# Forms of a mixture-of-experts stage: tested in another order, by a kind made on VectorE, and up to 96 tokens in four column tiles throughout

## What was changed

The forms stand in the order 96, 128, 64, 256. VectorE makes a kind from each count (0 for 65 to 96 tokens, 1 for 97 to 128, 2 for up to 64, 3 for more), and Tensor engine loads and tests the kind. In the 96 form the last step is cut into column tiles as well (twelve products of 128 columns a block), and all down projections become twelve products of 256 columns on four tiles. The last quarter of the output columns then lies on partitions 96 to 127, so ScalarE and VectorE copy it to partitions 0 to 95 of a fifth part of `y`, and the scatter has a second matmul for two of its eight parts; two more gated copies of `pick_out` select which of the two counts.

```diff
-        M.count = sb("count", [1, NE + 1], mybir.dt.int32)
+        M.kind = sb("kind", [1, NE + 1], mybir.dt.int32)
+        M.form = sb("form", [P, 2, NE])
...
-                    mm = pe.matmul(K.ps[0:1, 3, 2 * NE:3 * NE + 1], K.a("ones")[:, 0:1], M.member[:, r, :],
+                    mm = pe.matmul(K.ps[:, 3, 2 * NE:3 * NE + 1], K.a("ones"), M.member[:, r, :],
...
-                dve.tensor_copy(M.count[:], K.ps[0:1, 3, 2 * NE:3 * NE + 1])
+                dve.tensor_copy(kind[:, 3, :], K.ps[0:1, 3, 2 * NE:3 * NE + 1])
+                dve.tensor_scalar(M.form[:, 0, :], K.ps[:, 3, 2 * NE:3 * NE], 96.5, None, ALU.is_gt)
+                dve.tensor_scalar(M.form[:, 1, :], K.ps[:, 3, 2 * NE:3 * NE], 96.5, None, ALU.is_lt)
                 dve.tensor_copy(M.rank[:, :, 0:NE], K.ps[:, 3, 0:NT * NE].rearrange("p (t e) -> p t e", t=NT))\
                     .then_inc(s("rank"), 1)
+                dve.wait_ge(s("rank"), 1)
+                number = kind[:, 3, :]
+                dve.tensor_scalar(kind[:, 0, :], number, 64.0, 2.0, ALU.is_le, ALU.mult)
+                dve.tensor_scalar(kind[:, 1, :], number, 128.0, 2.0, ALU.is_gt, ALU.mult)
+                link(dve.tensor_scalar(kind[:, 2, :], number, 96.0, None, ALU.is_gt))
+                link(dve.tensor_tensor(kind[:, 0, :], kind[:, 0, :], kind[:, 1, :], ALU.add))
+                dve.tensor_tensor(M.kind[:], kind[:, 0, :], kind[:, 2, :], ALU.add)
...
-        pick_out = sb("pick_out", [P, 3, L])
+        pick_out = sb("pick_out", [P, 5, L])
         xg = sb("xg", [P, KT, L])
-        y = sb("y", [P, 4, 512])
+        y = sb("y", [P, 5, 512])
...
-                            elif N == 96 and w_ == 1024:
+                            elif N == 96:
+                                cw = w_ // 4
                                 for i in range(12):
                                     c, t = i // 3, i % 3
-                                    r, j = i // 4, i % 4
-                                    mm = pe.matmul(K.ps[32 * j:32 * j + 32, 4 + r // 2, (r % 2) * 256:(r % 2 + 1) * 256],
-                                                   xg[:, k, 32 * t:32 * t + 32], w[:, kk, 256 * c:256 * (c + 1)],
-                                                   start=(first and r % 2 == 0), stop=last, skip_group_check=True)
+                                    j, a = i % 4, i // 4 * cw
+                                    mm = pe.matmul(K.ps[32 * j:32 * j + 32, 4 + a // 512, a % 512:a % 512 + cw],
+                                                   xg[:, k, 32 * t:32 * t + 32], w[:, kk, cw * c:cw * (c + 1)],
+                                                   start=(first and a % 512 == 0), stop=last, skip_group_check=True)
...
-                        elif N == 96 and w_ == 1024:
-                            starts = [q * P for q in range(6)]
+                        elif N == 96:
+                            starts = [q * P for q in range(3 * w_ // 4 // P)]
...
                                     took(mm)
-                            elif N == 96 and w_ == 1024:
-                                for half in range(2):
-                                    for t in range(3):
-                                        i = q // 2 * 3 + t
-                                        c0 = i // 4 * 256 + q % 2 * P + i % 4 * 32
-                                        mm = pe.matmul(K.ps[32 * t:32 * t + 32, half, :], src[:, 0, c0:c0 + 32],
-                                                       w[:, q % CT, half * 512:(half + 1) * 512], start=first, stop=last,
-                                                       skip_group_check=True)
+                            elif N == 96:
+                                per = nq // 4
+                                for r in range(3):
+                                    for j in range(4):
+                                        t, c = (j, r) if j < 3 else (r, 3)
+                                        i = q // per * 3 + t
+                                        c0 = (i // 4 * per + q % per) * P + i % 4 * 32
+                                        mm = pe.matmul(K.ps[32 * j:32 * j + 32, r // 2, (r % 2) * 256:(r % 2 + 1) * 256],
+                                                       src[:, 0, c0:c0 + 32], w[:, q % CT, c * 256:(c + 1) * 256],
+                                                       start=(first and r % 2 == 0), stop=last, skip_group_check=True)
...
+                        elif tiles == 1 and f >= 6:
+                            pe.matmul(K.ps[:, f % 4, 0:L], y[:, 1, f % 4 * P:(f % 4 + 1) * P], pick_out[:, 3, :],
+                                      start=True, stop=False)
+                            mm = pe.matmul(K.ps[:, f % 4, 0:L], y[0:96, 4, (f - 6) * P:(f - 5) * P], pick_out[0:96, 4, :],
+                                           start=False, stop=True)
...
-                def by_count(tokens, step, sizes):
+                def by_kind(kind, step, sizes):
+
                     if len(sizes) == 1:
-                        step(sizes[0])
+                        step(sizes[0][1])
                         return
-                    with pe.If(tokens < sizes[0] + 1):
-                        step(sizes[0])
+                    with pe.If(kind < sizes[0][0] + 1):
+                        step(sizes[0][1])
                     with pe.Else():
-                        by_count(tokens, step, sizes[1:])
+                        by_kind(kind, step, sizes[1:])
 
                 pe.wait_ge(s("pick_in"), 1)
                 gather(0, L)
                 with pe.Fori(0, NE) as e:
-                    tokens = pe.value_load(M.count[0:1, bass.ds(e, 1)], min_val=0, max_val=L)
-                    by_count(tokens, lambda N: expert(e, N), EXPERT_SIZES)
+                    kind = pe.value_load(M.kind[0:1, bass.ds(e, 1)], min_val=0, max_val=3)
+                    by_kind(kind, lambda N: expert(e, N), list(enumerate(EXPERT_KINDS)))
                     pe.wait_ge(s("pick_in"), e + 2)
                     pe.wait_ge(s("evB"), e * NS + NS)
-                    next_tokens = pe.value_load(M.count[0:1, bass.ds(e + 1, 1)], min_val=0, max_val=L)
-                    by_count(next_tokens, lambda N: gather(e + 1, N, m0 + PER - 1), [P, L])
+                    next_kind = pe.value_load(M.kind[0:1, bass.ds(e + 1, 1)], min_val=0, max_val=3)
+                    by_kind(next_kind, lambda N: gather(e + 1, N, m0 + PER - 1), [(2, P), (3, L)])
                     pe.wait_ge(s("y_act"), e * 2 + 2)
                     pe.wait_ge(s("y_dve"), e * 2 + 2)
                     pe.wait_ge(s("pick_out"), e + 1)
-                    by_count(tokens, lambda N: scatter(e, N), [N for N in EXPERT_SIZES if N != 96])
+                    by_kind(kind, lambda N: scatter(e, N), [(1, P), (2, 64), (3, L)])
...
-                    for b in (0, 2):
-                        act.activation(y[:, b, :], K.ps[:, b, :], ACT.Copy).then_inc(s("y_act"), 1)
+                    act.activation(y[:, 0, :], K.ps[:, 0, :], ACT.Copy).then_inc(s("y_act"), 1)
+                    for t in range(2):
+                        act.activation(y[32 * t:32 * t + 32, 4, 0:256], K.ps[96:128, 0, 256 * t:256 * (t + 1)], ACT.Copy)
+                    act.activation(y[:, 2, :], K.ps[:, 2, :], ACT.Copy).then_inc(s("y_act"), 1)
...
+                    x.then_inc(s("picked"), 1)
+                    dve.wait_ge(s("picked"), e + 1)
+                    for t in range(2):
+                        x = dve.tensor_scalar(pick_out[:, 3 + t, :], pick_out[:, 0, :], M.form[:, t, bass.ds(e, 1)], None,
+                                              ALU.mult)
...
-                    for b in (1, 3):
-                        dve.tensor_copy(y[:, b, :], K.ps[:, b, :]).then_inc(s("y_dve"), 1)
+                    dve.tensor_copy(y[:, 1, :], K.ps[:, 1, :]).then_inc(s("y_dve"), 1)
+                    dve.tensor_copy(y[64:96, 4, 0:256], K.ps[96:128, 1, 0:256])
+                    dve.tensor_copy(y[:, 3, :], K.ps[:, 3, :]).then_inc(s("y_dve"), 1)
...
-EXPERT_SIZES = [64, 96, 128, 256]
+
+EXPERT_KINDS = [96, 128, 64, 256]
```

More of the change, by code:

```diff
@@ L1733, in phase_route @@
         rows = sb("rows", [NE, 2, L])
+        kind = sb("kind", [1, 4, NE + 1])
         with nc.Block() as block:
```

## What the kernel has to compute

```python
def swiglu(h, w1, w3, w2):
    return (jax.nn.silu(h @ w1) * (h @ w3)) @ w2

def moe_swiglu(h, router, w1, w3, w2):
    b, s_len, d = h.shape
    ht = h.reshape(-1, d)
    logits = (ht @ router).astype(jnp.float32)
    top_val, top_idx = lax.top_k(logits, TOP_K)
    gates = jax.nn.softmax(top_val, axis=-1)
    combine = jnp.sum(jax.nn.one_hot(top_idx, N_EXPERTS, dtype=jnp.float32) * gates[..., None], axis=1)
    out = jnp.zeros_like(ht)
    for e in range(N_EXPERTS):
        out = out + combine[:, e:e + 1].astype(ht.dtype) * swiglu(ht, w1[e], w3[e], w2[e])
    return out.reshape(b, s_len, d)
```

## Baseline

| | |
|---|---|
| time, median of 3 | 2511.06 us (2492.38 to 2512.25) |
| profiled execution | 2503.35 us, span 2501.5 us |
| PE busy | 2185.7 us, 87% of the span |
| weight loads (PEld) busy | 1440.5 us, 58% |
| DVE / ACT busy | 713.7 / 445.0 us |
| granted clock, mean | 0.929 of full speed |
| expert stage in this execution | 764 to 1851 us |
| first matmul of experts 1 to 6 | 913.23, 1085.59, 1231.81, 1341.79, 1450.13, 1596.04 us |
| their forms | 128, 96, 64, 64, 96, 64 (experts 0 and 7: 96) |

### Profiler output for the unedited kernel

One profiled execution on the slowest core, in us unless ns is written; L12 is line 12 of the kernel. 1 busy time (PEld: TensorE's weight loads), 2 busy tenths in 40 slices (PEclk: granted clock), 3 DMA queues, 4 the chain that ended last, 5 costly groups with the idle time before them and its releaser, 6 DMA issues. The chain is left out here.

```text
span 2501.5 us, 32836 instructions
## 1 busy us (share of the span) xinstructions
PE 2185.7 (87%) x13742; PEld 1440.5 (58%) x13743; DVE 713.7 (29%) x1345; ACT 445.0 (18%) x931; POOL 0.2 (0%) x4
## 2 busy tenths in 40 slices
PE   5898899989979979979888799878978956979997
PEld 3687788868855434444323254324437835668886
DVE  1583324136521111011112111212133257521112
ACT  1232100023321111111112111112121122210001
POOL 0000000000000000000000000000000000000000
PEclk7899999989969989999999999999989959679999
DMA  8553577545217948869699999799953620014440
GB/s 329 192 207 135 185 269 286 188 152 168 98 53 273 335 169 291 297 239 354 242 408 406 406 361 344 257 405 369 351 207 139 233 84 1 1 68 135 151 152 17
DMA packets 221679, 559.94 MB, mean 224 GB/s; under 512 B 12753, under 2 KB 111825, under 8 KB 212049
## 3 DMA queue, kind: packets, MB, share of 16 engines
q1 hardware_dynamic: 214528, 547.26, 60.3%
q10 hardware_dynamic: 6992, 10.29, 1.2%
HBM read 556.47 MB, written 1.05 MB: 223 GB/s over the span
## 5 line engine op out<-in xcount | busy, mean ns | idle before, releaser
L1608 PE MATMUL ps<-hT,ring 128*128 128x256 f32 x1408 | 317.2, 384 | 20.6 <-PEq L455 13.7
L1608 PEld LDWEIGHTS ps<-hT,ring 128*128 128x128 f32 x1408 | 270.2, 193 | 64.0 <-issue 16.1
L1958 PE MATMUL ps<-ring,experts_xg 128*32 128x256 f32 x4608 | 267.3, 385 | 27.8 <-issue 14.7
L2160 DVE TENSOR_TENSOR experts_h<-experts_h,experts_u 128x1024 f32<-128x1024 f32 (+1 forms) x64 | 67.0, 1088 | 677.7 <-ACT experts_h L2122 677.7
L1958 PEld LDWEIGHTS ps<-ring,experts_xg 128*32 128x32 f32 x4608 | 156.0, 111 | 133.1 <-issue 36.4
L1951 PE MATMUL ps<-ring,experts_xg 128*64 128x512 f32 (+1 forms) x768 | 164.6, 568 | 45.8 <-DMA ring<-in_moe_w 23.6
L1965 PE MATMUL ps<-ring,experts_xg 128*128 128x512 f32 x352 | 160.1, 608 | 18.0 <-issue 14.7
L2015 PE MATMUL ps<-ring,experts_hT 128*32 128x512 f32 x1152 | 170.0, 593 | 0.0
L1621 PE MATMUL ps<-ffn_h,ring 128*128 128x256 f32 x704 | 159.0, 379 | 0.0
L766 PE MATMUL ps<-hT,ring 128*128 128x256 f32 (+1 forms) x704 | 143.1, 390 | 9.7 <-PEq L455 6.8
L1621 PEld LDWEIGHTS ps<-ffn_h,ring 128*128 128x128 f32 x704 | 133.7, 190 | 18.1
(11 more groups left out here) (417 smaller groups left out, 2263.5 us busy)
## 6 DMA issues: line engine op xcount, KB each, us to landing
ring<-in_moe_w SPq DMA_DIRECT2D x336, 1024.0 KB, 6.2
ring<-in_ada_w SPq DMA_DIRECT2D x48, 1024.0 KB, 6.9
ring<-in_w_in SPq DMA_DIRECT2D x33, 1024.0 KB, 5.9
ring<-in_ffn_w SPq DMA_DIRECT2D x33, 1024.0 KB, 10.3
ring<-in_w_ada SPq DMA_DIRECT2D x24, 1024.0 KB, 7.1
ring<-in_w_up SPq DMA_DIRECT2D x22, 1024.0 KB, 5.0
ring<-in_w_out SPq DMA_DIRECT2D x12, 1024.0 KB, 6.1
ring<-in_w_down SPq DMA_DIRECT2D x11, 1024.0 KB, 4.9
```

What stands on the lines that cost most here:

```text
L1608: mm = pe.matmul(up(i, j), w[:, k, (i % CT) * P:(i % CT + 1) * P], K.hT[:, k, :], start=(k == 0), stop=(k == KT - 1))
L1958: mm = pe.matmul(K.ps[32 * j:32 * j + 32, 4 + r // 2, (r % 2) * 256:(r % 2 + 1) * 256], xg[:, k, 32 * t:32 * t + 32], w[:, kk, 256 * c:256 ...
L2160: v = dve.tensor_tensor(h[:, T, 0:w_], h[:, T, 0:w_], u_sb[:, T, 0:w_], ALU.mult)
```

## Expected

Tensor engine was taken to bound experts of 65 to 96 tokens (141 us), weight transfers those up to 64 (108 us). 2511 - 44 + 10 = 2477, called 2480 us as the small terms lean one way; range 2455 to 2505.

## Timing with the edit

New time over old: 1.0126, so slower.

The kernel after takes 2539.51 us (median of 4 runs, 2536.06 to 2543.04), the kernel before 2511.65 us beside it; the ratio is 1.0126, 95% interval 1.0091 to 1.016: slower by 1.3%. The prediction was 2480 us, with a range of 2455 to 2505.

What follows compares the result with a forecast made beforehand.

Steps and rivals of the forecast that it cites:

- Idle time before an expert is 4.6 us for each form skipped.: Tensor engine's starts after long iterations: idle 5.63, 9.90, 14.74 us by test order, read as about 4.6 us per form skipped.
- the 10 us: Expert starts in the new order: 45 us of idle time for 35.5, so 10 lost.
- The four 96 experts gain 44 us.: Experts of 65 to 96 tokens: cheaper products on four column tiles gain 11 us each, 44 us for four.
- a forecast 13 to 16: Last step's 16 up blocks in the 96 form: 384 records of 128 columns take 13 to 16 us, no change from 14.3.
- the 11 forecast net: Each 96 expert: 10.5 us from 24 down blocks and 1.8 from the last step, less added scatter matmuls and copies.
- its way to the other side: Strongest way to slower: up products at 55 ns a record, uncovered jump out of 96 body; about 2524 us; slower 0.05.
- Transfers take nothing back.: 96 experts gain 11 us yet stay above the 108 us that weight transfers pace, so the gain is kept.
- The kinds and gated copies, under 1 us.: VectorE's kinds and gated picks lie beside other work and cost under 1 us.

## Afterwards

### Why the prediction was wrong

**The main cause.** The kernel got slower because the new order of the forms makes the experts of up to 64 tokens fetch their instructions anew in each iteration. With the order put back alone the changed kernel took 2490.55 us; with the order changed alone the old kernel took 2545.92 us, against 2509.06 us for the kernel before in the same session. The traces of the expert stage alone agree: 1093.0 us with the old order and products, 1138.6 with only the order new, 1072.5 with only the products new, 1119.5 with both. There the order costs 45.6 and 47.0 us, and the products bring 20.5 and 19.1. The three 64 experts, whose matmuls are the same, went from 330.9 to 374.9 us: 44 us, more than the whole loss of 28 us. The second of two 64 experts in a row is the cleanest case. Before, it fetched no packet of instructions and took 108.3 us; after, 9 packets and 121.5 us. Over six kernels (before, after, and four variants) the two go together: 0, 0 and 0 packets with 108.3, 108.5 and 108.2 us, 9, 9 and 9 packets with 121.5, 124.7 and 129.7 us. One of the slow ones was the old kernel with nothing but a never-run body between gather and scatter; one of the fast ones had the 64 form last, farther from the loop's head than ever but right ahead of the gather code. These experts are paced by their weights at about 408 GB/s, and as the ring is full while Tensor engine stands still, each stall lengthens them in full.

**Two terms of the forecast failed.** It was the old time, less 44 us for the four experts of 65 to 96 tokens, plus 10 for the order. In the expert stage the order cost 46 us, not 10, and what was to bring 44 us brought about 20: 26 lost where 34 were to be won.

**"Idle time before an expert is 4.6 us for each form skipped."** This is the step behind the 10 us, and it had the mechanism wrong. It was read from three starts behind long iterations (5.63, 9.90, 14.74 us) and one behind a short one (1.13 us), and the short one was carried over to the new order unchanged. The same trace spoke against the rule: a 96 expert behind a 64 one, the form tested second, waited 1.39 and 1.40 us, not 4.6 more than the first. The 1.13 us became 13.26 us; the start of a 96 expert behind a 64 one went from 1.39 to 4.88 us. Where 14.7 us were forecast, from a 96 to a 64 expert, it was 7.44 and 6.97; 96 to 128 took 3.27 us for a forecast 9.9 and 128 to 96 took 2.92 for 5.4. All starts together came to 43.4 us for 39.4 before, so 4 lost where 10 were forecast, but only because the rises behind 64 experts (18.8 us) met falls behind the others. Not in the sum at all is the jump out of a 64 body: 15.9 us of idle time ahead of three gathers, which then also run slower. The 1.13 us was the sign that had been misread: no packet of instructions landed in the 8 us up to that start, so it said not that a 64 form is cheap to leave, but that the code ahead was already on the core.

**"The four 96 experts gain 44 us."** The products were priced well: the down projection fell to 5.36 us for four blocks, the last step's up projection to about 11 us for a forecast 13 to 16. The bodies of the first two such experts are 12.95 and 12.75 us shorter, better than the 11 forecast net. But the two behind a 64 expert are only 6.8 and 7.3 shorter, at a granted clock of 0.93 and 0.95 in place of 0.98 and 1.00, so the four bodies gave 39.8 us; with the old order put back they gave 50.7. Of the 39.8 us the experts kept 11.5, start gaps included, and 3.6 without these. The idle time between the last down product and the gather grew from nothing to between 5.7 and 6.0 us, and the gather from 3.73 to about 6 us at a low granted clock (0.58 in the traced one): 23.3 and 9.3 us over the four experts. The forecast had named this, 5 us each, only in its way to the other side. In the old order with the new products it is there too, 24.5 us over four experts; in the new order with the old products it is absent from all four. So the cause is the end of the body. The old one ends with 16 records of 7.13 us in all, and the two or three instruction packets land while they run; the new one ends with 96 records of 5.36 us in all, and two packets land in the idle time behind them. The new last step also idles within itself, 14.1 us over four experts (6.7 with the old order put back); one packet lands inside three of the four longer ones, so instructions coming in too slowly for products of 29 ns would fit, but no run tests it.

**"Transfers take nothing back."** True for the 96 experts, which stay above 137 us in every run. For the 64 experts it was never asked what a stall does to them.

**The kinds and gated copies, under 1 us.** Nothing speaks against this, but no run shows it alone: with the old order and all of them kept the kernel is 18.5 us faster than before, column tiles included. The added copies hold up the second half of the gather by 0.39 us behind a 64 expert and 0.58 behind the 128 one.

**What is left over.** 10.4 us of the longer span lie behind the experts, in attention code that is the same, at a granted clock of 0.54 against 0.65. The kernel with the old order put back has the same long rows there (28.2 us against 24.8 for the scores) and is still the fastest, so this is not the cause of the verdict; whether the change of timing ahead of it brings it on is open. How many blocks of instructions the core keeps, and by what rule it drops one, no run shows. That a 64 iteration touches few enough blocks in one layout and too many in the other is what the six kernels are consistent with.

The Trainium skill, "Runtime: NRT & Kernel Launch", section "Instruction fetch mechanics", says that instructions come in 16 KiB blocks and that a taken branch to a target outside "the current 2-page window forces a DMA fetch". The packets agree: 173 of them carry 2.83 MB. The window doesn't: the kernel before and two others ran a whole 64 expert, with jumps over the bodies of the other three forms, on no packet at all. After the change the second such expert, with the same matmuls, took in 9 blocks. The measurement decides: more than two blocks stay.

### What to carry to other kernels

In a loop with several forms of a body, lay out the code so that the iteration which has no slack runs over as few blocks of instructions as possible: its body beside the head of the loop or beside the code that follows, and no rarely run body between pieces that each iteration runs. Look at the instruction queue's packets iteration by iteration: here each idle time put down to "issue" of 2.9 us and more had packets landing inside it, those of 1.4 us and less had none, and an iteration with none is a gain that a reordering can lose. Ahead of a jump to code that isn't there yet, end a body with few and long matmuls: 16 records of 7.13 us covered the fetch, 96 records of 5.36 us did not.

### What the runs showed of the hardware

- A body that is never run can cost 2.7%: 2572.8 against 2509.06 us, for one test and one jump an iteration.
- A fetch ahead of the gather or scatter shows as 3.9 to 8.2 us of idle time on Tensor engine (5.35, 5.68, 5.46 us in the rows above). The granted clock falls with it, and the matmuls behind it run slower: the gather took 6.4 us at 0.58 of full speed in place of 3.7 at 1.00; from 1186 to 1190 us, at its start, the clock was 0.50, the lower of the two levels (1.2 GHz). A 96 expert's first 192 records took 12.9 us at 0.81 behind an idle time of 4.88 us, and 10.57 at 1.00 behind one of 0.71 us.
- Products of 128 columns on four column tiles ran at 29 ns a record (2.80 us for 96), almost exactly half of the 55 ns of those with 256 columns, though each has its own load of 32 columns. In the same step the engine then idled for 2.5 us.
